# Sparse attention of an encoder block: scores, values and row sums with 512 moving columns, and a division through DRAM

## What was changed

A unit of work is now 512 queries of one head instead of 128. The scores of a group are matmuls with up to 512 moving query columns (one key tile by 512 queries, or two key tiles on the diagonal, where only part of the queries is admissible); a head still has 36 groups of 512 columns. The values become the weights and the masked tiles the moving operand, so the product comes out transposed, as later stages want it, without transposes. The row sums come from another matmul with the same masked tiles and a 128x128 matrix of ones as weights, one group behind. VectorE copies product and one row of sums out of PSUM; the sums go to DRAM, come back as a 128x4 tile, are inverted, go to DRAM again and come back broadcast over 128 partitions; a multiply then writes the unit's output. The masked tiles are a ring of four. The mask is stored in the new order, by ScalarE copies of four tiles each.

```diff
+    sum_d = nc.dram_tensor("sum_s", [32, 512], F32).ap()
+    rcp_d = nc.dram_tensor("rcp_s", [32, 512], F32).ap()
...
-    Vaug = V(156 * KB, [32, 2, 129], BF16)
-    Es = [V((173 + s) * KB, [512], BF16) for s in range(3)]
-    PTs = [V((176 + s) * KB, [512], BF16) for s in range(3)]
-    Ons = [V(179 * KB + s * 256, [128], BF16) for s in range(2)]
-    wuk_s = [V((188 + 2 * s) * KB, [4, 256], BF16) for s in range(2)]
-    wuv_s = [V((192 + 2 * s) * KB, [4, 256], BF16) for s in range(2)]
+    Vh = V(156 * KB, [32, 2, 128], BF16)
+    Es = [V((172 + s) * KB, [512], BF16) for s in range(3)]
+    PTs = [V((175 + s) * KB, [512], BF16) for s in range(4)]
+    wuk_s = [V((179 + 2 * s) * KB, [4, 256], BF16) for s in range(2)]
+    wuv_s = [V((183 + 2 * s) * KB, [4, 256], BF16) for s in range(2)]
+    Ob = [V((187 + 2 * s) * KB, [512], F32) for s in range(3)]
+    rb = [V(193 * KB, [512], F32), svt.rearrange("p a b -> p (a b)")]
+    ones = V(195 * KB, [128], BF16)
+    sq = [V(195 * KB + 256 + 16 * s, [4], F32) for s in range(2)]
+    rq = [V(195 * KB + 288 + 16 * s, [4], F32) for s in range(2)]
...
-    groups = [(hh, i, sg) for hh in range(2) for i in range(8) for sg in range(i + 1)]
-    block_end = {n: 8 * hh + i for n, (hh, i, sg) in enumerate(groups) if sg == i}
+    def chunk_groups(c):
+
+        return ([[(kt, 0, 4)] for kt in range(16 * c + 4)]
+                + [[(16 * c + 4 + k, 1, 3), (16 * c + 12 + k, 3, 1)] for k in range(4)]
+                + [[(16 * c + 8 + 2 * m, 2, 2), (16 * c + 9 + 2 * m, 2, 2)] for m in range(2)])
+
+    CG = [chunk_groups(c) for c in range(2)]
+    CHUNK0 = [0, len(CG[0])]
+    groups = [(hh, c, m) for hh in range(2) for c in range(2) for m in range(len(CG[c]))]
     NG = len(groups)
-
-    def out_slots(n):
-
-        return [b for m, b in sorted(block_end.items()) if m + 3 == n or (n == NG - 1 and m + 3 > n)]
-
+    UNIT = [0, 10, 36, 46, 72]
...
+        for U in range(32):
+            if U % 4 == 3 and U < 24:
+                sp.wait_ge(p_QK, NG * (U // 4 + 1))
+                q_load(U // 4 + 2)
+            sp.wait_ge(v_S, U + 1)
+            sp.dma_start(out=sum_d[U:U + 1, :], in_=rb[U % 2][0:1, :]).then_inc(d_s1, 16)
+            sp.wait_ge(d_s1, 16 * (U + 1))
+            sp.dma_start(out=sq[U % 2], in_=sum_d[U].rearrange("(p f) -> p f", p=128)).then_inc(d_s2, 16)
+            sp.wait_ge(v_rq, U + 1)
+            sp.dma_start(out=rcp_d[U].rearrange("(p f) -> p f", p=128), in_=rq[U % 2]).then_inc(d_s3, 16)
+            sp.wait_ge(d_s3, 16 * (U + 1))
+            sp.dma_start(out=rb[U % 2], in_=rcp_d[U:U + 1, :].to_broadcast([128, 512])).then_inc(d_rb[U % 2], 16)
...
             def qk(n):
-                hh, i, sg = groups[n]
+                hh, c, m = groups[n]
                 G = hg * NG + n
                 if G >= 3:
                     pe.wait_ge(a_E, G - 2)
-                for k in range(4):
-                    kt = 4 * sg + k
-                    last = pe.matmul(ps[G % 3][:, k * 128:(k + 1) * 128], lhsT=KT[:, hh, kt * 128:(kt + 1) * 128], rhs=qT[hg % 2][:, hh, i * 128:(i + 1) * 128], start=True, stop=True)
+                o = 0
+                for kt, j, nb in CG[c][m]:
+                    last = pe.matmul(ps[G % 3][:, o:o + nb * 128], lhsT=KT[:, hh, kt * 128:(kt + 1) * 128],
+                                     rhs=qT[hg % 2][:, hh, (4 * c + j) * 128:(4 * c + 4) * 128], start=True, stop=True)
+                    o += nb * 128
                 last.then_inc(p_QK, 1)
+
+            def pv(n):
+                hh, c, m = groups[n]
+                G, U = hg * NG + n, 4 * hg + 2 * hh + c
+                if m == 0 and U >= 2:
+                    pe.wait_ge(v_S, U - 1)
+                    if U >= 3:
+                        pe.wait_ge(v_O, U - 2)
+                pe.wait_ge(v_PT, G + 1)
+                o = 0
+                for kt, j, nb in CG[c][m]:
+                    last = pe.matmul(ps[3 + 2 * U % 3][:, j * 128:512], lhsT=Vh[:, kt, hh, :], rhs=PTs[G % 4][:, o:o + nb * 128],
+                                     start=m == 0, stop=m == len(CG[c]) - 1 and o + nb * 128 == 512)
+                    o += nb * 128
+                last.then_inc(p_PV, 1)
+
+            def sums(n):
+                hh, c, m = groups[n]
+                G, U = hg * NG + n, 4 * hg + 2 * hh + c
+                if m == 0 and U >= 1:
+                    pe.wait_ge(v_O, U)
+                o = 0
+                for kt, j, nb in CG[c][m]:
+                    last = pe.matmul(ps[3 + (2 * U + 1) % 3][:, j * 128:512], lhsT=ones, rhs=PTs[G % 4][:, o:o + nb * 128],
+                                     start=m == 0, stop=m == len(CG[c]) - 1 and o + nb * 128 == 512)
+                    o += nb * 128
+                last.then_inc(p_SM, 1)
 
             qk(0)
             qk(1)
             for n in range(NG):
-                hh, i, sg = groups[n]
-                G = hg * NG + n
-                B = hg * 16 + hh * 8 + i
                 if n + 2 < NG:
                     qk(n + 2)
-                if sg == 0 and B >= 3:
-                    pe.wait_ge(v_On, B - 2)
-                pe.wait_ge(v_PT, G + 1)
-                for k in range(4):
-                    last = pe.matmul(ps[3 + B % 3][:, 0:129], lhsT=PTs[G % 3][:, k * 128:(k + 1) * 128], rhs=Vaug[:, 4 * sg + k, hh, :],
-                                     start=sg == 0 and k == 0, stop=sg == i and k == 3)
-                last.then_inc(p_PV, 1)
-                for b in out_slots(n):
-                    B = hg * 16 + b
-                    pe.wait_ge(v_On, B + 1)
-                    pe.wait_ge(*pj_free[u - 2])
-                    pe.transpose(out=psb[6 + u % 2][:, 0:128], in_=Ons[B % 2], identity=identb[:]).then_inc(p_To, 1)
-                    u += 1
+                pv(n)
+                if n:
+                    sums(n - 1)
+            sums(NG - 1)
...
                 if G >= 3:
                     act.wait_ge(v_PT, G - 2)
                 act.activation(out=Es[G % 3], in_=ps[G % 3][:, :], func=AF.Exp, scale=SCALE).then_inc(a_E, 1)
-                pend += [(n + 2, b) for b in out_slots(n)]
-                while pend and (pend[0][0] <= n or n == NG - 1):
-                    b = pend.pop(0)[1]
-                    B = hg * 16 + b
-                    act.wait_ge(p_To, B + 1)
-                    act.copy(out=ybT[:, 2 * hg + b // 8, b % 8 * 128:(b % 8 + 1) * 128], in_=psb[6 + u % 2][:, 0:128]).then_inc(a_yb, 1)
-                    u += 1
...
+        def take_out(U):
+            dve.wait_ge(p_PV, NG * (U // 4) + UNIT[U % 4 + 1])
+            dve.tensor_copy(out=Ob[U % 3], in_=ps[3 + 2 * U % 3][:, :]).then_inc(v_O, 1)
+
+        def take_sums(U):
+            dve.wait_ge(p_SM, NG * (U // 4) + UNIT[U % 4 + 1])
+            dve.tensor_copy(out=rb[U % 2][0:1, :], in_=ps[3 + (2 * U + 1) % 3][0:1, :]).then_inc(v_S, 1)
+
+        def invert(U):
+            dve.wait_ge(d_s2, 16 * (U + 1))
+            dve.reciprocal(out=rq[U % 2], in_=sq[U % 2]).then_inc(v_rq, 1)
+
+        def normalise(U):
+            hg, hh, c = U // 4, U // 2 % 2, U % 2
+            dve.wait_ge(d_rb[U % 2], 16 * (U // 2 + 1))
+            dve.tensor_tensor(out=ybT[:, 2 * hg + hh, c * 512:(c + 1) * 512], in0=Ob[U % 3], in1=rb[U % 2], op=ALU.mult).then_inc(v_yb, 1)
+
         u = 0
         for hg in range(8):
             for e in range(1, 32, 2):
@@ -966,30 +1020,40 @@
                     dve.tensor_copy(out=KT[:, hh, sg * 512:(sg + 1) * 512], in_=b[:, :]).then_inc(v_pj, 1)
                 else:
                     st2 = e - 16
-                    dve.tensor_copy(out=Vaug[:, 2 * st2:2 * st2 + 2, :, 0:128], in_=b[:, :].rearrange("p (a b c) -> p a b c", a=2, b=2)).then_inc(v_pj, 1)
-            u += 32 + 16
-            pend = []
+                    dve.tensor_copy(out=Vh[:, 2 * st2:2 * st2 + 2, :, :], in_=b[:, :].rearrange("p (a b c) -> p a b c", a=2, b=2)).then_inc(v_pj, 1)
+                if hg and e == 11:
+                    invert(4 * hg - 1)
+                if hg and e == 23:
+                    normalise(4 * hg - 1)
+            u += 32
             for n in range(NG):
-                hh, i, sg = groups[n]
+                hh, c, m = groups[n]
                 G = hg * NG + n
-                o = 2 * i * (i + 1) + 4 * sg
                 dve.wait_ge(a_E, G + 1)
-                if G >= 3:
-                    dve.wait_ge(p_PV, G - 2)
-                dve.tensor_tensor(out=PTs[G % 3], in0=Es[G % 3], in1=MT[:, o:o + 4, :].rearrange("p a b -> p (a b)"), op=ALU.mult).then_inc(v_PT, 1)
-                if n in block_end:
-                    pend.append((n + 2, n))
-                while pend and (pend[0][0] <= n or n == NG - 1):
-                    m = pend.pop(0)[1]
-                    B = hg * 16 + block_end[m]
-                    dve.wait_ge(p_PV, hg * NG + m + 1)
-                    if B:
-                        dve.wait_ge(v_On, B)
```

(108 more changed lines are left out.)

1 line of the change is left out of this document (removed).

## The program it belongs to

```python
def rms_norm(x, g):
    xf = x.astype(jnp.float32)
    y = xf * lax.rsqrt(jnp.mean(xf * xf, axis=-1, keepdims=True) + EPS)
    return (y * g.astype(jnp.float32)).astype(x.dtype)
...
def indexer_sparse_attention(q, c_kv, q_idx, k_idx, w_idx, w_uk, w_uv):
    ...
        score = jnp.where(adm[None], score, -jnp.inf)
        _, sel = lax.top_k(score, k_sel)
        valid = (sel // CHUNK) <= (q_pos[None, :, None] // CHUNK)
        c_sel = jax.vmap(lambda c, i: c[i])(c_kv, sel)
        q_lat = jnp.einsum("bthd,chd->bthc", qb, w_uk)
        att = jnp.einsum("bthc,btkc->bthk", q_lat, c_sel).astype(jnp.float32) * B_HEAD_DIM ** -0.5
        att = jnp.where(valid[:, :, None, :], att, -jnp.inf)
        p = jax.nn.softmax(att, axis=-1).astype(c_sel.dtype)
        o_lat = jnp.einsum("bthk,btkc->bthc", p, c_sel)
        return jnp.einsum("bthc,chd->bthd", o_lat, w_uv)
```

## Where the time went without the edit

| what | before |
|---|---|
| device time, median of 3 | 3490.78 us |
| lowest run | 3471.94 us |
| profiled execution, span of its slowest core | 3469.5 us |
| spans of the 8 cores | 3444.3 to 3469.5 us |
| TensorE matmul busy | 2944.7 us, 85% |
| VectorE busy | 1472.5 us, 42% |
| ScalarE busy | 1190.0 us, 34% |
| exponential, 128x512 (ScalarE L802) | x576, mean 596 ns |
| mask multiply, 128x512 (VectorE L979) | x576, mean 424 ns |
| TensorE idle before value matmuls (L586) | 105.9 us, of it 102.5 waiting for VectorE L979 |

### One profiled run, no edit

One profiled execution on the slowest core, in us unless ns is written; L12 is line 12 of the kernel. 1 busy time (PEld: TensorE's weight loads), 2 busy tenths in 40 slices (PEclk: granted clock), 3 DMA queues, 4 the chain that ended last, 5 costly groups with the idle time before them and its releaser, 6 DMA issues.

```text
span 3469.5 us, 51953 instructions; the slowest of 8 cores (3444.3 to 3469.5 us)
## 1 busy us (share of the span) xinstructions
PE 2944.7 (85%) x17808; PEld 1520.6 (44%) x17808; DVE 1472.5 (42%) x2414; ACT 1190.0 (34%) x2086; POOL 153.1 (4%) x140
## 2 busy tenths in 40 slices
PE   3888899999998888888876526988699999999996
PEld 1444344444444555556552213433344444444442
DVE  2662687876776555555550451221301211201214
ACT  3651577777722665555652110000210000000002
POOL 1000000000000000000000000000000000000000
PEclk9999899999999999999998768998799999999998
DMA  7429223433473000000039307858635644654653
GB/s 191 148 96 150 40 53 64 71 66 73 95 164 86 14 14 14 14 14 17 2 52 180 49 10 130 153 117 136 111 49 85 85 62 73 85 73 61 85 73 121
DMA packets 269626, 275.29 MB, mean 79 GB/s; under 512 B 12992, under 2 KB 238272, under 8 KB 263232
## 3 DMA queue, kind: packets, MB, share of 16 engines
q0 software_dynamic: 225536, 156.08, 33.1%
q1 hardware_dynamic: 43840, 115.90, 10.3%
HBM read 390.28 MB, written 37.75 MB: 123 GB/s over the span
## 4 chain that ended last, share of the span: by engine, by line
PE 71%; DVE 12%; issue 7%; DMA 4%; ACT 4%; another core or an unknown queue 1%; DVEq 1%; ACTq 0%; SPq 0%; POOL 0%; POOLq 0%
PE ps L103 49%; PE ps L488 9%; PE ps L517 3%; PE ps L499 3%; DVE arena L939 3%; DVE arena L979 3%; PE ps L586 3%; ACT arena L802 2%; DMA arena<-w_in 2%; PE ps L571 1%; DMA arena<-w_ob 1%; PE ps L425 1%; DMA arena<-x_all 1%; DMA arena<-w_out 1%
## 5 line engine op out<-in xcount | busy, mean ns | idle before, releaser
L103 PE MATMUL ps<-arena 128*128 128x512 bf16 (+2 forms) x8832 | 1824.3, 367 | 128.4 <-DMA arena<-w_in 46.2
L103 PEld LDWEIGHTS ps<-arena 128*128 128x128 bf16 x8832 | 848.5, 98 | 1088.0 <-issue 220.3
L488 PE MATMUL ps<-arena 128*128 128x512 bf16 x2048 | 542.0, 382 | 0.0
L939 DVE TENSOR_SCALAR_CACHE_REDUCE arena<-arena 128x512 bf16<-128x512 f32 (+7 forms) x160 | 418.0, 2613 | 21.0 <-DVE arena L933 1.5
L764 ACT ACTIVATE arena<-ps,arena 128x512 bf16<-128x512 f32 x576 | 377.7, 689 | 97.5 <-PE ps L499 75.6
L802 ACT ACTIVATE arena<-ps 128x512 bf16<-128x512 f32 x576 | 314.4, 596 | 83.0 <-PE ps L571 67.8
L842 ACT ACTIVATE arena<-ps 128x512 f32<-128x512 f32 x88 | 52.5, 597 | 800.3 <-PE ps L103 800.2
L586 PE MATMUL ps<-arena 128*128 128x129 bf16 x2304 | 226.1, 221 | 105.9 <-DVE arena L979 102.5
L488 PEld LDWEIGHTS ps<-arena 128*128 128x128 bf16 x2048 | 201.7, 99 | 244.9 <-issue 7.8
L979 DVE TENSOR_TENSOR arena<-arena 128x512 bf16<-128x512 bf16 x576 | 240.7, 424 | 136.5 <-ACT arena L802 72.3
L1070 DVE TENSOR_TENSOR arena<-ps,arena 128x512 bf16<-128x512 f32 x88 | 60.9, 692 | 550.8 <-PE ps L103 550.8
(11 more groups left out here) (126 smaller groups left out, 1441.9 us busy)
## 6 DMA issues: line engine op xcount, KB each, us to landing
arena<-w_in POOLq DMA_DIRECT2D x27, 2048.0 KB, 18.9
arena<-x_all SPq DMA_DIRECT2D x32, 1024.0 KB, 5.8
arena<-w_ff_gate POOLq DMA_DIRECT2D x22, 1024.0 KB, 10.4
arena<-w_ff_up POOLq DMA_DIRECT2D x22, 1024.0 KB, 14.7
arena<-w_ff_down POOLq DMA_DIRECT2D x12, 1536.0 KB, 18.4
g_s<-arena SPq DMA_DIRECT2D x64, 256.0 KB, 2.6
arena<-g_s SPq DMA_DIRECT2D x64, 256.0 KB, 5.1
arena<-w_oa POOLq DMA_DIRECT2D x8, 1024.0 KB, 11.5
```

Of the source, the lines that this page charges most:

```text
L103: last = pe.matmul(out, lhsT=lhsT(kc), rhs=rhs(kc), start=kc == 0, stop=kc == n - 1)
L488: mm = pe.matmul(ps[3 + 4 * (u % 2)][:, :], lhsT=WF[u // 8 % 2][:, kc, c * 128:(c + 1) * 128], rhs=xnT[:, kc, th * 512:(th + 1) * 512], st ...
L939: dve.tensor_scalar(out=Mtm[:, 0:nk], in0=sc[:, 0:nk], scalar1=mid[:, c], scalar2=0.0, op0=ALU.is_gt, op1=ALU.add, accum_out=cnt[:, cc]).t ...
```

## Measured

Slower: a run takes 1.8% more time than it did.

The changed kernel took 3541.87 us (median of 4 runs, 3530.42 to 3550.07) against 3481.36 us of the kernel before beside it (4 runs). In some executions of any of these kernels the cores of one half of the chip run at a lower clock and the time is some per cent longer; these are left out of every ratio. The ratio is 1.0178, 95% interval 1.0141 to 1.0214: slower by 1.8%, some 62 us. Measured again later, beside the last of the experiments, the same changed kernel gave 1.0109 (1.0019 to 1.0200).

A forecast was written before the change was run, and what follows sets the result against it. The scores-to-product chain, not TensorE, was taken to bound the attention groups. Sums at +25 us and VectorE's added work at +15 us, with removals and the DRAM trip mostly hidden, led to 3,525 us, range 3,470 to 3,590.

The forecast's parts named there:

- A chain, not TensorE, sets the pace of the groups: Attention score groups: scores-to-product chain with rings of three sets 0.72 us a group; TensorE's work, 0.65 us after, stays under.
- The sums cost the turn 0.2 us although TensorE idles 0.6 us: Attention turn of three groups: sums stand between product and next scores, making 2.3 us, 0.77 us a group against 0.72.
- +25 us for the sums and +15 us for VectorE's added copies, while what is removed was mostly hidden: Attention stage: sums add 25 us over 576 groups, VectorE's copies and multiplies 2 us a round net; removed work mostly hidden.
- The vectors' way through DRAM has six to eight microseconds and is mostly hidden: Sum vectors' DRAM trip in the attention stage: six to eight us before VectorE needs them, so mostly hidden.
- Its tail is covered by the next stage's matmuls: End of the attention stage: the DRAM trip's tail is covered by matmuls of the next stage; no time given.

The follow-up runs named there:

- the last of the experiments: Changed kernel with VectorE coming later to inversion and multiply, and the next stage's loads issued ahead of the last trip; ratio 1.0044 (0.9950 to 1.0137).

## Looking back

### Why the prediction was right in direction and size, and wrong on where

The forecast was 3,525 us, inside a range of 3,470 to 3,590 us and slower than before by about 40 us (40 us on the 3490.78 us that it had would have been 3,531 us); 3541.87 us were measured, 1.8% slower. The main cause of the measured outcome is the division's trip through DRAM, four small transfers for each unit of 512 queries, which the forecast had put down as mostly hidden: with the trip left out, the changed kernel is 0.42% slower than before (interval 0.25 to 0.59%), with it 1.78% (1.41 to 2.14%). The difference is 1.36%, about 47 us of the 62. The rest, 15 us, is the new shape of the groups. These two ratios come from separate measurements; by the profiled executions, in the mean of the cores, the trip is 32 us, the new shape 13 us, and 13 us lie ahead of the attention stage in cores with a lower granted clock.

- **"A chain, not TensorE, sets the pace of the groups": right.** The next scores are issued only behind the product three groups back, so a turn of three groups is product, (sums,) scores, exponential, mask. The turn was forecast at 2.3 us and took 2.30 us. Letting the scores run three groups ahead, with all the work kept, brought a group from 0.77 to 0.65 us and the stage from 708 and 711 us down to 650 us, each on the two cores where VectorE stood least at the trip.
- **"The sums cost the turn 0.2 us although TensorE idles 0.6 us": right, and it showed alone.** One matmul of 512 columns per group, added to the kernel before and to nothing else, lengthened the attention stage by 32.9 us (0.17 us a turn) and the time by 1.03% (0.65 to 1.41%). That is the one matmul of a turn that stands between a product and the next scores. The turn's two others were hidden: of an estimated 124 us of added matmuls (576 at the 0.216 us that they stand apart) 91 us did not lengthen the stage.
- **"+25 us for the sums and +15 us for VectorE's added copies, while what is removed was mostly hidden": mis-sized.** Without the trip, sums and copies and removals together cost the stage 12.8 us (688.4 to 701.2 us), not 40. The sums alone cost 32.9 us in the kernel before, so if the parts add, all else that changed gave back about 20 us, where the forecast had 15 us of cost. The 128 transposes, their copies on ScalarE and the small divisions, 16 a round, are then not as well hidden as the forecast had them. That is inferred and not shown: the wider matmuls and the fourth masked tile lie in the same difference, and no run took one of them alone.
- **"The vectors' way through DRAM has six to eight microseconds and is mostly hidden": this is the step that failed.** A store of 2 KB in 16-byte pieces and the broadcast behind it took 4.4 us each where they were slow, units share one queue in order, and VectorE waits in front of the masked products, so a late vector stops the chain: a wait of 1.11 us on VectorE, and the multiply behind it, left 2.14 us between two products of TensorE. Over the profiled execution that made the stage 20 us longer in the mean (721.3 against 701.2 us) and between 707.5 and 736.1 us by core. VectorE stood at the trip for 6.1 to 36.0 us within the stage, 18.7 us in the mean; with that taken off, all eight cores stand at 699 to 705 us, where the kernel without the trip has 700 to 705 us. The forecast had counted groups until the data is wanted and had not priced the four transfers: a store and a broadcast of 4.4 us each are 8.8 us, over its six to eight.
- **"Its tail is covered by the next stage's matmuls": wrong too.** The last trip takes 13 us (first issue 1884.43, the load behind it at 1897.39), and the next stage's 7 MB of loads are queued behind it. They then meet the third load of w_in (input weights that the next stage needs), for which TensorE waited 26.00 us where it had waited 8.79 us on the same core before. Stage end to spatial mixing grew by 12.4 us; without the trip it was back at 89.2 us (89.1 before), and with three loads merely issued ahead of the trip at 93.1 us.

The errors had opposite signs and nearly cancelled: 40 us forecast for matmuls and copies against 13, none for the trip, in the stage and behind it, against 32 in the mean of the cores' spans. The sum was good by that luck, not by its terms.

What stays open: the slowest core was hit harder than the mean. Of the mean's growth of 57 us in the profiled execution, 13 us lie ahead of the stage, in cores with a lower granted clock there, and don't recur in the second measurement, which gave 1.09% (0.19 to 2.00%). By that one the trip would be worth 0.7%, about 23 us, more than the 15 us of the rest, though its interval reaches below the 0.42% of the kernel without the trip. One part of the transfers' slowness has its place: in the last round each core's VectorE stood once for 5.3 to 8.6 us at the 2 KB of sums, while two loads of 2 MB for the next stage were under way. Beyond that, the small transfers are slow in some executions and quick in others, and no run settles what decides it. That VectorE's waits and not the traffic make the cost in the stage rests on the subtraction above. The direct trial gained little: with VectorE coming to the trip's data one to six groups later the stage took 707.2 us, against 709.5 us of the changed kernel in its quieter execution, which had only 6.9 us of such waits in the mean to lose (3.2 us were left).

The Trainium skill, "DMA: Bandwidth & Descriptors", section "Anatomy of one DMA — SWDGE (gpsimd) path", gives a DMA a fixed cost of about 2.0 us, most of it the receipt of the last write. That section is on transfers issued by GpSimd, these were issued by SyncE. By it the four transfers of a trip would be an estimated 8 us; the trace has 13.0 us for the last trip (core 2), inversion and multiply included, and that is the number to plan with.

### What to carry to other kernels

Before work is put into an engine's idle time, ask whether that time lies inside a loop of dependences: here three matmuls of 0.22 us were put into each turn of three groups, the idle time took in the two that lay beside the chain, and the one in the chain cost most of its length, 0.17 us. One more buffer of lookahead bought more than all of it, 0.12 us a group. A detour over DRAM in several small transfers must be priced as a chain, transfer by transfer, with its worst landing and with the large loads that run beside it, and the consumer should come to it where a wait stops nothing else. At the end of a stage, look at what is queued behind the last small transfer: large loads that start 12 us late can cost the next stage as much again. Put ahead of the small transfers, they delay these in turn, from 13 to some 40 us here, which only a result that nobody needs soon can bear.

### What the runs showed of the hardware

The same small transfers cost very different times on different cores of one execution. The waits of the issuing queue for the store of the inverted sums, over the changed kernel's stage (us in total, times, longest), core 0:

```profile
SPq L342 <- DMA rcp_s<-arena: 106.4, 32, 9.4
```

and core 6:

```profile
SPq L342 <- DMA rcp_s<-arena: 51.1, 32, 4.2
```

3.3 us a store on one core and 1.6 us on another, for the same 2 KB; in the second measurement core 0 had 44.5 us for its 32, so it isn't that core's place.

Beside large loads the store of the sums, 2 KB from one partition, is slower as well: it held the next issue for 1.2 us with the DMA engines otherwise idle (core 6, 1% busy between 1800 and 1812 us), for 4.3 us while two loads of 2 MB came in on another queue (core 6, last round), and for 13.0 to 16.4 us when 6 MB of loads had been issued ahead of it on its own queue. The Trainium skill, "DMA: Bandwidth & Descriptors", section "Latency and other measured facts", puts the access latency of HBM at 0.2 us on average and 2 us at high load, and says "Lighter HBM load → smaller fixed cost". A spread of 1.7 us between two cores fits that. By that sentence the store beside the two loads should be the slower one, and the trace agrees; its rise of 3.1 us is more than the 1.8 us between the page's two figures.

A wait for data also lowered the clock of what came after it. Three stretches of the changed kernel (core 2) around its wait for w_in: stretch, its length, busy us of each engine, granted clock, DMA share, GB/s.

```profile
1906.00:1916.00 10.00, 6.40 (x30) 2.72 (x28) 0.00 (x0) 1.65 (x6) 1.14 (x1) 1.00 1.02 227
1926.00:1936.00 10.00, 0.00 (x0) 0.00 (x0) 0.00 (x0) 0.00 (x0) 0.00 (x0) 0.50 1.05 289
1938.00:1941.00 3.00, 2.60 (x7) 0.98 (x8) 0.00 (x0) 0.00 (x0) 0.00 (x0) 0.50 1.19 150
```

TensorE was at 1.00 (2.4 GHz) when it ran dry, at 0.50 (1.2 GHz) while it stood for 26 us, and still at 0.50 in the first microseconds of matmuls behind it. The Trainium skill, "TensorE: Matmul & The Clock Gate", section "What's actually happening", states these two levels and that the lower one is the state of rest; by that rule, the trace agrees.
